# A first stage in another order, and the gate and up projections of an MLP tile in one go

## What was changed

- `a_ticks(0)`: the pieces of `kk`, `it`, `V` and the samples' S5 are laid between the samples' retention steps `rs`, and each piece is one step of its own; all of them use the PSUM bank 3, and `rs` keeps banks 0 and 2.
- The samples' retention states: 5 buffers for loads and 3 for stores (6 and 2 before), the stores issued by SP in place of ACT, one in the same step as its sample.
- The start: `consts` is loaded ahead of `x`, ACT begins the S5 set-up before it waits for `consts`, DVE's power table comes earlier in the set-up, the rotary angles come after the norm, GpSimd does five steps of its set-up first and waits for `x` before the third to fifth weight loads.
- The scratch of GpSimd's set-up has its place beside the buffers `qT`, `kT` and `vtok` no longer, so the waits of the first retention tiles for it are gone.
- `slot_order` issues the "f" steps in pairs. In the MLP of segment 0 (two spans of columns) `silu` and the product with the up projection come one place earlier.
- Mixer A of segments 1 to 3 has its rotary angles computed at the third and fifth column, and in mixer C one piece of GpSimd's work is at another step.

```diff
@@ a_ticks
-RSLOTS = 6
+RSLOTS, RSTORES = 5, 3
...
-    out = cols + [v[4], g[4], sc[4], v[0], g[0], v[1], sc[0]] + rs[0:2] + [g[1], ok[0]] + rs[2:4] + [v[2], sc[1]]
-    out += [rs[4], yk[0], yt[0], rs[5], g[2], ok[1]] + rs[6:8] + [v[3], sc[2], rs[8], yk[1], yt[1], rs[9], g[3], ok[2]] + rs[10:12]
-    out += [sc[3], rs[12], yk[2], yt[2], rs[13], ok[3]] + rs[14:16] + [("ro", 0), ("it", 0), yk[3], yt[3], ("kk", 0)]
-    out += V[0:2] + [("rf", 0)] + V[2:4] + [yk[4], yt[4]] + Y[0:4] + [("ge", 0), ("ss", 0)]
+    kk, it, ss = [[(name, i) for i in range(8)] for name in ("kk", "it", "ss")]
+    out = cols + [v[4], g[4], sc[4], v[0], g[0], v[1], sc[0], rs[0], kk[0], rs[1], kk[1], g[1], ok[0], kk[2], rs[2], kk[3], v[2], sc[1], kk[4], rs[3]]
+    out += [yk[0], yt[0], kk[5], rs[4], g[2], ok[1], kk[6], rs[5], kk[7], rs[6], v[3], sc[2], it[0], rs[7], yk[1], yt[1], it[1], g[3], ok[2], it[2]]
+    out += [rs[8], it[3], rs[9], ss[0], sc[3], yk[2], yt[2], rs[10], V[0], ok[3], rs[11], V[1], rs[12], yk[3], yt[3], V[2], rs[13], V[3], rs[14], rs[15]]
+    out += [("ro", 0), ss[1], ("rf", 0), Y[0], Y[1], yk[4], yt[4], Y[2], Y[3], ("ge", 0)]
     return out + glu
@@ the samples' retention
-def rets_store_act(K, L, s):
-    K.act.wait_ge(K.S["rs_new"], s)
-    K.nc.scalar.dma_start(out=K.ret_s[s].rearrange("h p d -> p h d"), in_=L.so[s % 2]).then_inc(K.D["out_rs%d" % (s % 2)](s), 16)
+def rets_store_sp(K, L, s):
+    K.sp.wait_ge(K.S["rs_new"], s)
+    K.nc.sync.dma_start(out=K.ret_s[s].rearrange("h p d -> p h d"), in_=L.so[s % RSTORES]).then_inc(K.D["out_rs%d" % (s % RSTORES)](s), 16)
...
-    if s >= 3:
-        K.pe.wait_ge(S["rs_new"], s - 3)
+    if s >= 2:
+        K.pe.wait_ge(S["rs_new"], s - 2)
...
-    if s >= 2:
-        V.wait_ge(K.D["out_rs%d" % (s % 2)], s - 2)
+    if s >= RSTORES:
+        V.wait_ge(K.D["out_rs%d" % (s % RSTORES)], s - RSTORES)
@@ ret_v_act, ret_scm_dve, rets_dve
-    if t == 0 and seg == 0:
-        K.act.wait_ge(S["p_s5"], "cE", NC8 // 2)
...
-    elif seg == 0:
-        K.dve.wait_ge(S["p_s5"], "cE", NC8 // 2)
...
-        V.wait_ge(S["p_s5"], "T")
@@ the start: a_act, a_dve, a_pool, sp_program, pool_program
     if seg == 0:
+        s5_setup_act(K, L)
         K.act.wait_ge(K.D["consts_in"])
-        s5_setup_act(K, L)
...
-        if seg == 0 and kind == "col" and i == 1:
+        if kind == "col" and i == 4:
             rope_act(K, L, seg)
...
+        if kind == "col" and i == (0 if seg == 0 else 2):
+            rope_dve(K, L, seg)
...
     if seg == 0:
-        next(setup)
+        for i in range(5):
+            next(setup)
...
     K.nc.sync.dma_start(out=L.spb, in_=K.s5w_d[:, 0:560]).then_inc(K.D["s5p_in"](), 16)
+    K.nc.sync.dma_start(out=K.consts, in_=K.consts_d).then_inc(K.D["consts_in"](), 16)
     load_x_sp(K, 0, 0)
-    K.nc.sync.dma_start(out=K.consts, in_=K.consts_d).then_inc(K.D["consts_in"](), 16)
...
-    for i in range(MRING):
+    for i in range(2):
+        mix_load_pool(K, 0, i)
+    wait_x(K, K.pool, 0, 0, 1)
+    for i in range(2, MRING):
         mix_load_pool(K, 0, i)
@@ slot_order
-        while done * total < acc * FFN_MAIN - 0.5 * total:
-            out.append("f")
-            done += 1
+        while done * total < acc * FFN_MAIN - 1.0 * total:
+            out += ["f", "f"]
+            done += 2
@@ ffn_act, ffn_dve
+        if f > 0 and last == 1:
+            ffn_silu_act(K, n, f - 1)
...
-        if f > 0:
+        if f > 0 and last == 0:
             ffn_silu_act(K, n, f - 1)
...
-        yield
-        if f > 0:
+        if f > 0 and last == 1:
+            ffn_act_dve(K, n, f - 1)
+        yield
+        if f > 0 and last == 0:
             ffn_act_dve(K, n, f - 1)
```

More of the change, by code:

```diff
@@ L742, in s5_setup_dve @@
     tt(ab_im, L.mag, L.sinA, M)
+    for lo, n in ((2, 1), (3, 2), (5, 4)):
+        base = [L.pw[ri][:, lo - 1, :].unsqueeze(1).broadcast_to([128, n, 16]) for ri in range(2)]
+        low = [L.pw[ri][:, 1:1 + n, :] for ri in range(2)]
+        u = [x[:, 0:n, :] for x in L.u4s]
+        tt(u[0], low[0], base[0], M)
+        tt(u[1], low[1], base[1], M)
+        tt(u[2], low[0], base[1], M)
+        tt(u[3], low[1], base[0], M)
+        tt(L.pw[0][:, lo:lo + n, :], u[0], u[1], B)
+        tt(L.pw[1][:, lo:lo + n, :], u[2], u[3], A, "pw", lo)
     p_re, p_im = L.cosA, L.sinA
@@ L765, in s5_setup_dve @@
     tt(L.f_im, L.t1, L.rden, M)
[L767 to L776, removed]
     fr, fi = [x.unsqueeze(2).broadcast_to([128, 16, 16]) for x in (L.f_re, L.f_im)]
@@ L887, in s5_setup_pool @@
     do(p.memset(L.T, 0.0), "T")
[L890 to L902, removed]
@@ L905, in s5_it_act, with s5_it_pe @@
[L905 to L912, removed]
+def s5_it_pe(K, L, i):
+    ri, hf = i // 2, i % 2
+    K.pe.wait_ge(K.S["v_s5"], "X", ri)
+    if i > 0:
+        K.pe.wait_ge(K.S["s_it"], i - 1)
+    else:
+        K.pe.wait_ge(K.S["s_it"], "k", 7)
+    b = K.ps[3].bitcast(BF16)
+    for j in range(8):
+        ins = K.nc.tensor.transpose(out=b[:, j * 128:(j + 1) * 128], in_=L.X[ri][:, 8 * hf + j].rearrange("p e c -> p (e c)"), identity=K.identb)
+    ins.then_inc(K.S["s_xtr"](i), 1)
@@ L914, in s5_k_pe, with s5_it_act @@
+def s5_it_act(K, L, i):
+    ri, hf = i // 2, i % 2
+    K.act.wait_ge(K.S["s_xtr"], i)
+    K.nc.scalar.copy(out=flat(L.IT[ri][:, 8 * hf:8 * hf + 8, :]), in_=K.ps[3].bitcast(BF16)).then_inc(K.S["s_it"](i), 1)
+def s5_k_pe(K, L, i):
     S = K.S
+    q, g2 = i // 2, i % 2
+    rows = slice(64 * g2, 64 * g2 + 64)
     K.pe.wait_ge(S["p_s5"], "YE", 1, 1)
     K.pe.wait_ge(S["v_s5"], "bb16", 1)
[L917 to L930, removed]
@@ L933, in s5_k_act @@
[L933 to L939, removed]
+    if i > 0:
+        K.pe.wait_ge(S["s_it"], "k", i - 1)
+    else:
+        K.pe.wait_ge(S["r_scm"], "kd", 0, 4)
+    for pl in range(4):
+        j = 4 * q + pl
+        for ri in range(2):
+            ins = K.nc.tensor.matmul(K.ps[3][0:16, pl * 128:(pl + 1) * 128], lhsT=L.bb16[ri][rows, j, :],
+                                     rhs=L.YE[ri][rows, j, 1:9, :].rearrange("p e c -> p (e c)"), start=ri == 0, stop=ri == 1)
@@ L942, in s5_t_sp, with s5_k_act @@
+    ins.then_inc(S["s_xtr"]("k", i), 1)
+def s5_k_act(K, L, i):
+    q, g2 = i // 2, i % 2
+    K.act.wait_ge(K.S["s_xtr"], "k", i)
+    K.nc.scalar.copy(out=L.KA[0:16, 4 * q:4 * q + 4, g2, :], in_=K.ps[3][0:16].rearrange("p (a b) -> p a b", a=4)).then_inc(K.S["s_it"]("k", i), 1)
 def s5_t_sp(K, L):
-    K.sp.wait_ge(K.S["s_it"], "k", 3, 1)
+    K.sp.wait_ge(K.S["s_it"], "k", 7)
     K.sp.wait_ge(K.S["p_s5"], "T")
@@ L956, in s5_save_sp @@
     K.sp.wait_ge(K.D["t_in"], 7)
+    K.sp.wait_ge(K.S["s_it"], 3)
     for name in S5_TABLES:
@@ L1174, in unshuffle_s_sp, with s5_v_bank @@
     nc.sync.dma_start(out=L.ygs.rearrange("p t f n -> p t (f n)"), in_=K.ys_d.rearrange("t g c f n -> (g c) t (f n)")).then_inc(K.D["y_in2"](), 16)
+def s5_v_bank(K, seg):
+    return K.ps[3 if seg == 0 else B2]
 def s5_v_pe(K, n, ft):
@@ L1188, in s5_v_pe @@
     else:
-        K.pe.wait_ge(S["s_it"], "k", 3, 1)
+        K.pe.wait_ge(S["ss_tt"], "new", 1)
     it = s5_it(K, L, seg, ft)
@@ L1203, in s5_in_dve @@
     M, A, B = ALU.mult, ALU.add, ALU.subtract
-    bre, bim = K.ps[B2][:, 0:256], K.ps[B2][:, 256:512]
+    bre, bim = s5_v_bank(K, seg)[:, 0:256], s5_v_bank(K, seg)[:, 256:512]
     ce, se = s5_cs(K, L, seg, ft)
@@ L1260, in s5_out_pool, with s5_y_out @@
                         in1=L.pm[1].rearrange("p (a b) -> p a b", a=4), op=op).then_inc(S["s_sb"](seg, ft, ri), 1)
-def s5_y_out(K, ft, g2):
+def s5_y_out(K, seg, ft, g2):
+    if seg == 0:
+        return K.ps[3][:, 256 * g2:256 * g2 + 256]
     return K.ps[(B3, B2)[g2]][:, 256 * (ft % 2):256 * (ft % 2) + 256]
@@ L1277, in s5_y_pe @@
         K.pe.wait_ge(S["s_skip"], seg, ft - 1)
+    elif seg > 0:
+        K.pe.wait_ge(S["s_rot"], seg, 3)
     else:
-        K.pe.wait_ge(S["s_rot"], seg, 3)
+        K.pe.wait_ge(S["ss_tt"], "skip", 1)
     K.pe.wait_ge(S["s_sb"], seg, ft, 1)
@@ L1283, in s5_y_pe @@
         rows = slice(64 * g2, 64 * g2 + 64)
+        if seg == 0 and g2 == 1:
+            K.pe.wait_ge(S["s_yps"], "first", ft)
         for pl in range(4):
             j = 4 * ft + pl
-            b = s5_y_out(K, ft, g2)[:, pl * 64:pl * 64 + 64]
+            b = s5_y_out(K, seg, ft, g2)[:, pl * 64:pl * 64 + 64]
             K.nc.tensor.matmul(b, lhsT=T[:, 2 * pl + g2, :], rhs=L.U[:, gcol(2 * j + g2), :], start=True, stop=False)
@@ L1290, in s5_y_pe @@
                                          start=False, stop=ri == 1)
+        if seg == 0 and g2 == 0:
+            ins.then_inc(S["s_yps"]("first", ft), 1)
     ins.then_inc(S["s_yps"](seg, ft), 1)
@@ L1361, in s5_last_dve, with s5s_pe @@
     do(K.s5carry[:, 1, :], L.t1, L.t2, A, 5)
-def s5s_pe(K, L):
+def s5s_pe(K, L, part):
     S = K.S
[L1366 to L1375, removed]
+    if part == 0:
+        K.pe.wait_ge(K.D["us_in"], 3)
+        K.pe.wait_ge(S["s_it"], 3)
+        for j in range(16):
+            for g2 in range(2):
```

(89 more changed lines are left out.)

23 lines of the change are left out of this document (4 added, 19 removed).

## What the kernel has to compute

```python
def _s5(u, s_re0, s_im0, ...):            # u: (batch, l, 512)
    mag = jnp.exp(lam_re * dt); ang = lam_im * dt
    ab_re, ab_im = mag * jnp.cos(ang), mag * jnp.sin(ang)
    bb_re = f_re[..., None] * b_re - f_im[..., None] * b_im
    ...
    _, _, s_re, s_im = lax.associative_scan(combine, (a_re, a_im, bu_re, bu_im), axis=1)
    y = einsum(s_re, c_re) - einsum(s_im, c_im) + d_skip * ug
    y = jax.nn.gelu(y)
    out = y * jax.nn.sigmoid(y @ glu_w + glu_b)
    ...
def _retention(q, k, v, s0):              # per chunk of 128; samples bring their own s0
    scores = einsum(qc, kc) * decay
    o = einsum(scores, vc) + einsum(qc * q_dec, s)
    s = chunk_dec * s + einsum(kc * k_dec, vc)
    ...
def _conv_ffn(h, buf, w_gate, w_up, conv_w, conv_b, w_down):
    gpre = h @ w_gate                      # 1024 -> 2816
    ext = jnp.concatenate([buf, gpre], axis=1)
    conv = conv_b + conv_w[0] * ext[:, 0:l]
    for j in range(1, CONV_W):
        conv = conv + conv_w[j] * ext[:, j:j + l]
    y = (jax.nn.silu(conv) * (h @ w_up)) @ w_down
    return y, ext[:, l:]
```

## The kernel as it stood

| | |
|---|---|
| median of 3 runs | 2701.92 us (2693.72 to 2786.91) |
| profiled execution | 2693.12 us, span of its slowest core 2691.6 us |
| PE busy | 2008.3 us, 75% |
| DVE busy | 1232.1 us, 46% |
| ACT busy | 1105.9 us, 41% |
| POOL busy | 535.4 us, 20% |
| mean granted TensorE clock, slowest core | 0.861 |
| PE busy, 100 to 400 us | 154.9 of 300 us, granted clock 0.53 to 0.81 |
| PE busy, 400 to 2600 us | 1799.8 of 2200 us |

### Profiler output for the unedited kernel

One profiled execution on the slowest core, in us unless ns is written; L12 is line 12 of the kernel. 1 busy time (PEld: TensorE's weight loads), 2 busy tenths in 40 slices (PEclk: granted clock), 3 DMA queues, 4 the chain that ended last, 5 costly groups with the idle time before them and its releaser, 6 DMA issues.

```text
span 2691.6 us, 35818 instructions; the slowest of 8 cores (2654.9 to 2691.6 us)
## 1 busy us (share of the span) xinstructions
PE 2008.3 (75%) x11103; PEld 1085.4 (40%) x11273; DVE 1232.1 (46%) x2638; ACT 1105.9 (41%) x2234; POOL 535.4 (20%) x823
## 2 busy tenths in 40 slices
PE   1655456767778879766668889877797889788995
PEld 0334333444545546434445334333333443344442
DVE  3733445533335444356334455365434553455352
ACT  1212133344253442242444575243535653566261
POOL 1540301201121120113111232122112321223110
PEclk9765578888997786888889899887898989889998
DMA  5314644454754546844548746856685467446685
GB/s 120 65 43 96 153 93 84 86 115 86 136 83 105 120 73 174 158 79 88 118 84 157 140 68 107 157 100 132 118 163 100 72 112 136 88 74 111 114 139 130
DMA packets 166632, 294.56 MB, mean 109 GB/s; under 512 B 35616, under 2 KB 106400, under 8 KB 165152
## 3 DMA queue, kind: packets, MB, share of 16 engines
q0 software_dynamic: 58176, 211.84, 46.4%
q1 hardware_dynamic: 99824, 76.23, 9.8%
q10 hardware_dynamic: 8448, 4.20, 0.5%
HBM read 471.72 MB, written 31.72 MB: 187 GB/s over the span
## 4 chain that ended last, share of the span: by engine, by line
PE 51%; ACT 13%; DVE 11%; DMA 9%; issue 9%; POOL 3%; SPq 2%; DVEq 0%; ACTq 0%; another core or an unknown queue 0%; POOLq 0%
PE ps L379 10%; PE ps L369 9%; PE ps L397 8%; PE ps L2232 5%; PE ps L597 4%; DMA arena<-wd 3%; DMA arena<-wc 3%; ACT L457 2%; ACT arena L457 2%; PE ps L1016 2%; DVE arena L324 2%; PE ps L1538 2%; PE ps L2640 2%; PE ps L2223 1%; DMA ret_s<-xT 1%
## 5 line engine op out<-in xcount | busy, mean ns | idle before, releaser
L379 PE MATMUL ps<-arena 128*128 128x512 bf16 (+1 forms) x1719 | 405.6, 390 | 164.2 <-DVE arena L468 159.8
L369 PE MATMUL ps<-arena 128*128 128x512 bf16 (+1 forms) x1722 | 367.8, 362 | 41.5 <-ACT arena L439 25.9
L397 PE MATMUL ps<-arena 128*128 128x512 bf16 (+1 forms) x1735 | 331.4, 345 | 27.5 <-DMA arena<-wd 22.7
L379 PEld LDWEIGHTS ps<-arena 128*128 128x128 bf16 x1760 | 187.1, 110 | 342.7 <-issue 212.4
L2232 PE MATMUL ps<-arena 128*128 128x512 bf16 (+1 forms) x945 | 215.3, 375 | 101.4 <-DMA arena<-wc 48.5
L429 ACT COPY arena<-ps 128x512 f32<-128x512 f32 (+1 forms) x220 | 110.3, 501 | 411.5 <-PE ps L369 408.5
L369 PEld LDWEIGHTS ps<-arena 128*128 128x128 bf16 x1760 | 175.8, 103 | 194.3 <-issue 70.1
L397 PEld LDWEIGHTS ps<-arena 128*128 128x128 bf16 x1760 | 172.8, 99 | 180.4 <-issue 44.5
L236 POOL DMA_DIRECT2D arena<-wgu x176 | 95.4, 542 | 686.9 <-PE ps L379 614.9
L468 DVE TENSOR_TENSOR arena<-arena,ps 128x512 bf16<-128x512 f32 (+1 forms) x220 | 125.8, 588 | 219.7 <-ACT arena L457 207.2
L2232 PEld LDWEIGHTS ps<-arena 128*128 128x128 bf16 x960 | 97.0, 105 | 207.9 <-issue 145.4
(11 more groups left out here) (262 smaller groups left out, 2980.4 us busy)
## 6 DMA issues: line engine op xcount, KB each, us to landing
arena<-wgu POOLq DMA_DIRECT2D x176, 512.0 KB, 6.8
arena<-wd POOLq DMA_DIRECT2D x88, 512.0 KB, 7.2
arena<-wc POOLq DMA_DIRECT2D x64, 512.0 KB, 7.0
arena<-wab POOLq DMA_DIRECT2D x40, 512.0 KB, 6.0
arena<-wo POOLq DMA_DIRECT2D x32, 512.0 KB, 7.2
xT<-xp SPq DMA_DIRECT2D x6, 2048.0 KB, 11.7
xT<-hg SPq DMA_DIRECT2D x32, 256.0 KB, 5.4
hg_s<-xT SPq DMA_DIRECT2D x32, 256.0 KB, 4.2
```

The lines of the kernel that those rows point to most:

```text
L369: ins = nc.tensor.matmul(K.ps[u % 2][:, 0:wd], lhsT=w[:, 0, k, :], rhs=L.hT[:, k, c0:c0 + wd], start=k == 0, stop=k == KT - 1)
L379: ins = nc.tensor.matmul(K.ps[2 + u % 2][:, 0:wd], lhsT=w[:, 1, k, :], rhs=L.hT[:, k, c0:c0 + wd], start=k == 0, stop=k == KT - 1)
L397: ins = nc.tensor.matmul(K.ps[b][:, 0:wd], lhsT=w, rhs=L.actT[:, f, c0:c0 + wd], start=f == 0, stop=f == FT - 1)
```

## Forecast, written ahead of the run

Slot 0 was taken as bound by a chain of small steps and waits, later slots mostly by TensorE. Slot 0's 119 us less about 24 gave 95 net, later slots zero: 2700 to 2605 us, range 2550 to 2665 (8 in 10).

## Measured

The kernel now needs 1.1% less time.

| | before | changed |
|---|---|---|
| median of 4 runs | 2698.57 us (2693.72 to 2786.91) | 2669.39 us (2663.09 to 2746.87) |
| profiled execution | 2693.12 us, slowest core 2691.6 us | 2669.2 us, slowest core 2667.6 us |
| slot 0, start to the first gate projection of slot 1, mean of 8 cores | 373.1 us | 298.6 us |
| slots 1 to 8, mean of 8 cores | 2273 us | 2329 us |

The ratio is 0.989, with a 95% interval of 0.9856 to 0.9924: 1.1% faster, where 3.5% was forecast.

A forecast was written before the change was run, and what follows sets the result against it.

The forecast's parts named there:

- pairs count zero, give or take 40 us: Later slots: DVE's product may wait for silu in a pair, but longer matmul stretches cover the mixer; zero, give or take 40 us.
- leaving the up projection's wait alone: Later slots: up projections' 157.0 us wait for DVE's product stays, as the same two mixer steps stand between them.
- The other side: Each of 176 pairs delays the next mixer step about 1 us, slot 0 gains only 60: about 2816 us; slower by over 2% 0.05.
- its terms: Slot 0: savings of 30, 29, 15 and 45 us make 119 us; about 24 come back, 95 net.
- The first term: Start of slot 0: constants loaded first and rotary angles after the norm save 30 us before the first projection column.
- The end of the wait for GpSimd's tables: Slot 0, first retention tiles: their 28.6 us wait for GpSimd's tables, whose scratch shares their memory, goes; 29 us.
- the stores and for tables, scan and samples' S5 laid between retention steps: Slot 0: a third buffer and prompt stores save some 15 us; work laid between retention steps saves 45 of 97 us.
- less 24: Slot 0: engines must still do the moved work where it now stands, so about 24 of 119 us come back.

## Looking back

### Why the prediction was wrong

The kernel became 1.1% faster, not 3.5%: 2669 us, outside the range of 2550 to 2665 us. Three large effects hide in that small number. Slot 0, the first mixer alone, became 74.5 us shorter. Silu and product one place earlier in segment 0's MLPs are worth 103 us in slots 1 and 3, which hold these MLPs. The pairs cost some 170 us. The main cause of the poor outcome is the pairs: with the MLP's steps issued one at a time and all the rest of the change kept, the kernel took 2498.6 us, 171 us less than with pairs and 7.3% less than before.

- **The step that failed: pairs count zero, give or take 40 us.** The prediction saw that in a pair DVE's product may wait for silu, and held that longer stretches of matmuls would cover the mixer meanwhile. They don't. In single steps a mixer step lies between ScalarE's silu and DVE's product, so DVE mostly finds silu done. In a pair DVE comes to the product while ScalarE still has to wait for the gate, copy it and do the linear step and silu. DVE's wait for silu rose from 207.2 us before to 534.1 us. In itself that costs nothing on an engine that is 46% busy; but DVE executes in order, so what the mixer wants from it comes late as well. From single steps to pairs TensorE's waits for DVE in mixer steps rose from 125 to 196 us (mean of the eight cores). How much such waiting can cost is shown by a kernel with single steps throughout, but with DVE's product and taps moved to where they meet silu: it took 2637.2 us, 139 us more than without that move. In the slots with the MLPs of segments 1 to 3, whose tiles have one span of columns, that alone lengthened the time by 137 us, where pairs lengthen it by 112. With pairs kept and silu and product put earlier in every MLP, 70 of these 112 us came back.
- **Its reason for leaving the up projection's wait alone failed too.** "Between two up projections stand the same two mixer steps as before" is so, and the wait fell, from 159.8 to 96.1 us. But the earlier silu did that: with it and single steps the wait was 51.9 us, so pairs brought 44 us of it back. It lies almost wholly in slots 1 and 3, where a two-span tile fills both banks.
- **Part of the price is clock.** In the fourth slot, at a granted clock of 0.94 with single steps and 0.87 with pairs, the same matmuls took 239.0 and 255.4 us, while TensorE's idle time grew from 33.0 to 50.6 us. The trace shows the two together; no run here varied the clock alone. This agrees with the Trainium skill, TensorE: Matmul & The Clock Gate, section "What's actually happening", by which the clock has a level of 1.2 and one of 2.4 GHz, set by how busy the array has been. The clock records of both traces hold these two levels alone, half and full; 0.94 and 0.87 are means over the slot.
- **The other side was named with its mechanism and given too small a chance.** The prediction said that each of 176 pairs might leave the next mixer step waiting about 1 us for DVE, 176 us in all. The direction is right, and that the sum meets the measured 171 us is in part luck: the mixer's waits for DVE grew by 71 us, and the rest is the up projection's wait, other waits and longer matmuls. As the time on that side it gave 2816 us, above all because it counted no gain in the later slots.
- **A gain was not counted at all.** The prediction doesn't mention silu and the product one place earlier in the two-span MLPs. With them at the old place, pairs gone, the kernel took 2611.5 us against 2498.6 us, a difference of 113 us; the two slots concerned went back to 336 and 342 us, from 285 and 290. TensorE's wait of the up projection for DVE's product was 162.9 us with the late silu and 51.9 us with the early one. Of this wait before the change, which the prediction read and left as it was, 151 of 160 us lay in these two slots (mean of the eight cores).
- **Slot 0 went as described, and its terms were too large: 74.5 us measured, 95 predicted.** The first term was right: 30 us were counted for constants first and angles later, and the first projection column starts 28.4 us earlier. That column starts at 63.3 us before the change, though, not at 82.75 as the prediction read; the line of the chain at 82.75 us is a later group of its matmuls. The end of the wait for GpSimd's tables was counted as 29 us, DVE's wait. TensorE's wait behind them was 21.2 us, and from the retention's first tile to the scores of the first prompt tile 18.6 us came. For the stores and for tables, scan and samples' S5 laid between retention steps 60 us, less 24, were counted: 36 us. The stores' wait is gone from the trace, but only 22 us came, 17 ahead of the first S5 output and 5 behind it. Behind it the S5 output's shuffle through DRAM, 12.6 us, now lies on the chain where the samples' shuffle of 8.9 us was, so this shuffle explains a few us at most of what is missing; why the woven stretch ahead of it gained so little wasn't tried.

What stays open: in the slots with one-span MLPs the pairs with early silu still cost 42 of 112 us, with DVE's wait moved to the first tap (250.4 us). How much of that is DVE and how much is TensorE's two mixer steps in a row wasn't separated; with TensorE alone in pairs these slots were 56 us longer than in single steps, so that share need not be small. In slots 1 and 3 the pairs cost 56 us, and the trace shows 39 us more of TensorE's wait at the up projection there.

### What to carry to other kernels

When two programs are woven into in-order engines, look at each pair of a producer and a consumer on different engines and ask what lies between them in the consumer's order: work of the other program put there hides the producer's latency, and moving two steps together takes it away. The engine that then stands still need not be a busy one; what counts is who waits for what comes after it in its order. And a small total can be the sum of large parts: one run with a single part undone found 171 us in a change that had moved the time by 26.

### What the runs showed of the hardware

- A wait on DVE, 46% busy, came back on TensorE partly as slower matmuls: 34 of the 110 us by which the pairs lengthened five slots (cores 3 and 4 of the two kernels) are longer busy time for the same matmuls, and 76 us are idle time.
- ScalarE's switch to the silu table took 1.28 us wherever it came, and in the stretch shown of the kernel where DVE meets silu it lay inside DVE's wait of 5.63 us. The Trainium skill, ScalarE: Activation LUTs, section "What ACT_TABLE_LOAD costs", gives about 1283 ns for the load, as here, and a drain of about 1380 ns besides. There the load began 0.02 us after the activation ahead of it had ended, and silu 0.01 us after the load; the measurement decides, and no such drain is seen.
